# Expert weight loads divided between two issuing engines: even ones by SyncE, odd ones by GpSimd

### Which function is being tuned?

```python
def moe_swiglu(h, router, w_gate, w_up, w_down):     # 8 experts, top 2, expert width 3584
    t = h.reshape(B * S, D)
    logits = (t @ router).astype(jnp.float32)
    top_vals, top_idx = lax.top_k(logits, TOP_K)
    gates = jax.nn.softmax(top_vals, axis=-1)
    combine = jnp.sum(jax.nn.one_hot(top_idx, N_EXPERTS) * gates[..., None], axis=1)
    out = jnp.zeros_like(t)
    for e in range(N_EXPERTS):
        out = out + combine[:, e:e + 1] * swiglu(t, w_gate[e], w_up[e], w_down[e])
    return out.reshape(B, S, D)
```

### What was edited?

The loop over an item's loads becomes a helper that takes the issuing engine, a first load and a step. SyncE issues loads 0, 2, 4, ... and GpSimd, behind its other work, loads 1, 3, 5, ... of the first eight items. Each of the two reads the item's expert number for itself. Items past the eighth, which occur only if an expert has more tokens than its slots hold, are still issued by SyncE alone. The waits and the slots are those of before.

```diff
+        def expert_loads(eng, first, step, e, i):
+            for m in range(first, LOADS, step):
+                n = slot_of(m, i)
+                if isinstance(i, int) and i * LOADS + m < SLOTS:
+                    slot_clear(eng, n)
+                else:
+                    load_used(eng, *load_before(m, i))
+                slot, arrived = slots[n], load_full[n]
+                if m < 2 * DT:
+                    kind, t = ("gate", "up")[m // DT], m % DT
+                    src = a["moe_w_" + kind][0][bass.ds(e, 1), t * P:(t + 1) * P, :].rearrange("o d f -> (o d) f")
+                    eng.dma_start(slot, src).then_inc(arrived, 16)
+                    continue
...
+        def expert_of(eng, n):
+
+            return eng.value_load(item_expert[0:1, n], min_val=0, max_val=E - 1)
+
+        def later_loads(eng, parity):
+
+            eng.wait_ge(order_ready, 1)
+            for n in range(1, E):
+                expert_loads(eng, parity, 2, expert_of(eng, slice(n, n + 1)), n)
...
-            expert_loads(0, 0)
-            sp.wait_ge(order_ready, 1)
-            for n in range(1, E):
-                expert_loads(expert_of(slice(n, n + 1)), n)
-
+            expert_loads(sp, 0, 2, 0, 0)
+            later_loads(sp, 0)
...
                     with sp.Fori(0, E) as n:
-                        expert_loads(expert_of(bass.ds(n, 1)), before_pass + n)
+                        expert_loads(sp, 0, 1, expert_of(sp, bass.ds(n, 1)), before_pass + n)
...
+            expert_loads(pool, 1, 2, 0, 0)
+            later_loads(pool, 1)
```

More of the change, by code:

```diff
@@ L782, in from_bank, with slot_clear @@
             return p[:, 0:PART].rearrange("p (f r) -> p r f", f=QUAD)
+        def slot_clear(eng, n):
+            if n < AREA_SLOTS:
+                last = -(-(n + 1) * SLOT // unit_size)
+                eng.wait_ge(low_done, N_MOE - RAW + last)
+            elif n < AREA_SLOTS + SPLIT:
+                used(eng, N_MOE - SPLIT + n - AREA_SLOTS)
+            elif n < 2 * AREA_SLOTS:
+                used(eng, N_MOE - 1)
+            elif n == 2 * AREA_SLOTS:
+                full(eng, ("oT1", 0))
+            else:
+                full(eng, ("oT1", FT // 2 - 1))
+        def expert_loads(eng, first, step, e, i):
[3 more added lines that the diff above has]
+                    slot_clear(eng, n)
+                else:
+                    load_used(eng, *load_before(m, i))
[5 more added lines that the diff above has]
+                    continue
+                w = a["moe_w_down"][0][bass.ds(e, 1), :, :].rearrange("o (p r) d -> (o p) (r d)", p=P)
+                c0 = (m - 2 * DT) * SLOT
+                if m == LOADS - 1 and parted(i):
+                    eng.dma_start(slot[:, 0:SLOT - D], w[:, c0:c0 + SLOT - D]).then_inc(arrived, 16)
+                    eng.dma_start(slot[:, SLOT - D:SLOT], w[:, c0 + SLOT - D:c0 + SLOT]).then_inc(last_rows_full, 16)
+                    continue
+                eng.dma_start(slot, w[:, c0:c0 + SLOT]).then_inc(arrived, 16)
+        def expert_of(eng, n):
[4 more added lines that the diff above has]
+                expert_loads(eng, parity, 2, expert_of(eng, slice(n, n + 1)), n)
         block = ctx.enter_context(nc.Block())
```

### What does the profiler show before the change?

The page is one execution under the profiler, slowest core; times in us unless marked ns, Lnnn a source line. Parts: engine busy times, 40 slices in busy tenths (PEclk is TensorE's granted clock), DMA queues, the critical chain, the costliest instruction groups (busy, mean ns, idle before and its releaser), DMA issues.

```text
span 1228.3 us, 22470 instructions
## 1 busy us (share of the span) xinstructions
PE 1185.1 (96%) x10156; PEld 615.4 (50%) x10156; DVE 388.0 (32%) x679; ACT 244.9 (20%) x363; POOL 18.1 (1%) x28
## 2 busy tenths in 40 slices
PE   9999999999999999999999997999999799999977
PEld 7888888889877443233333332344323233332322
DVE  5967766567775202002002100200210110021012
ACT  6675444354563010000010010001000000000001
POOL 3000000000110000000000000000000000000000
PEclk9999999999999999999999999999999899999989
DMA  9746664566349799899999999999999999999994
GB/s 313 254 137 193 202 195 132 188 208 205 106 166 402 298 409 366 346 428 426 426 425 426 426 426 425 425 427 425 425 426 427 425 425 426 426 424 427 426 426 169
DMA packets 75312, 419.39 MB, mean 341 GB/s; under 512 B 4406, under 2 KB 38304, under 8 KB 50640
## 3 DMA queue, kind: packets, MB, share of 16 engines
q1 hardware_dynamic: 74592, 416.65, 84.5%
q10 hardware_dynamic: 416, 1.09, 0.3%
q0 software_dynamic: 208, 0.20, 0.1%
HBM read 416.86 MB, written 1.06 MB: 340 GB/s over the span
## 4 chain that ended last, share of the span: by engine, by line
PE 75%; DMA 17%; DVE 4%; issue 2%; ACT 1%; POOL 1%; POOLq 0%; DVEq 0%; SPq 0%
PE bank L1851 74%; DMA late_area<-in_moe_w_up 6%; DMA raw_area<-in_moe_w_up 6%; DMA late_area<-in_moe_w_gate 3%; DMA free_later<-in_moe_w_up 3%; DVE free_later L1437 1%; ACT free_later L1084 1%; DMA free_later<-bias_dram 1%; PE bank L1894 0%; DMA bias_dram<-free_later 0%; DVE split_area L732 0%; DVE free_later L763 0%; DVE peak L1447 0%; POOL split_area L956 0%; POOL free_later L938 0%
## 5 line engine op out<-in xcount | busy, mean ns | idle before, releaser
L1851 PE MATMUL bank<-split_area 128*128 128x512 f32 (+1 forms) x1848 | 331.0, 339 | 1.1 <-DVE split_area L1336 0.8
L1851 PE MATMUL bank<-raw_area,late_area 128*32 128x448 f32 (+2 forms) x2612 | 309.2, 558 | 11.6 <-DMA raw_area<-in_moe_w_up 11.6
L1851 PE MATMUL bank<-late_area 128*32 128x448 f32 (+2 forms) x2576 | 301.7, 554 | 7.4 <-DMA late_area<-in_moe_w_up 6.9
L1851 PEld LDWEIGHTS bank<-split_area 128*128 128x128 f32 x1848 | 283.4, 189 | 42.6 <-issue 4.5
L1851 PEld LDWEIGHTS bank<-raw_area,late_area 128*32 128x32 f32 (+1 forms) x2612 | 102.2, 114 | 209.9 <-issue 202.4
L1851 PEld LDWEIGHTS bank<-late_area 128*32 128x32 f32 (+1 forms) x2576 | 100.8, 113 | 199.8 <-issue 199.2
L1851 PE MATMUL bank<-free_later,late_area 128*32 128x448 f32 (+3 forms) x1340 | 166.8, 563 | 8.8 <-DMA free_later<-in_moe_w_up 8.1
L732 DVE TENSOR_TENSOR split_area<-raw_area,split_area 128x2048 fp32r<-128x2048 f32 (+1 forms) x56 | 122.7, 2195 | 47.3 <-ACT split_area L710 47.3
L710 ACT CAST split_area<-raw_area 128x2048 fp32r<-128x2048 f32 (+1 forms) x59 | 107.9, 1836 | 72.2 <-PE bank L1851 70.1
L1851 PEld LDWEIGHTS bank<-free_later,late_area 128*32 128x32 f32 (+2 forms) x1340 | 55.3, 118 | 115.0 <-issue 107.9
L1736 DVE COPY next_slots<-bank 96x3 f32<-96x3 f32 x8 | 1.2, 156 | 339.8 <-PE bank L1851 339.8
(11 more groups left out here) (202 smaller groups left out, 426.4 us busy)
## 6 DMA issues: line engine op xcount, KB each, us to landing
raw_area<-in_moe_w_gate SPq DMA_DIRECT2D x28, 1792.0 KB, 28.4
late_area<-in_moe_w_up SPq DMA_DIRECT2D x26, 1792.0 KB, 32.4
late_area<-in_moe_w_down SPq DMA_DIRECT2D x26, 1792.0 KB, 34.9
raw_area<-in_moe_w_down SPq DMA_DIRECT2D x25, 1792.0 KB, 35.8
late_area<-in_moe_w_gate SPq DMA_DIRECT2D x24, 1792.0 KB, 28.5
raw_area<-in_moe_w_up SPq DMA_DIRECT2D x24, 1792.0 KB, 29.0
free_later<-in_moe_w_up SPq DMA_DIRECT2D x14, 1792.0 KB, 28.5
free_later<-in_moe_w_gate SPq DMA_DIRECT2D x12, 1792.0 KB, 29.9
```

Of the source, the lines that this page charges most:

```text
L1851: return nc.tensor.matmul(out, lhsT, rhs, start=start, stop=stop, **kw)
```

### How long did it take before?

| what | value |
|---|---|
| median of 3 runs | 1228.89 us (1228.01 to 1229.05) |
| the profiled execution's own time | 1230.08 us |
| its span | 1228.3 us |
| TensorE busy | 1185.1 us (96%) |
| bytes moved | 419.39 MB, mean 341 GB/s |
| queue of SyncE and its share of 16 engines' span | 74592 packets, 416.65 MB, 84.5% |
| queue of GpSimd | 208 packets, 0.20 MB, 0.1% |
| TensorE's waits for loads of expert weights from 395 us on | 26.9 us in total, all but 0.3 for up weights |

### Did it help?

Change in run time: +0.32%.

| | before | with the change |
|---|---|---|
| median of 11 runs each | 1230.79 us (1228.01 to 1232.72) | 1234.06 us (1232.08 to 1235.88) |
| the profiled execution | 1230.08 us, span 1228.3 us | 1235.34 us, span 1233.7 us |

The ratio is 1.0032, with a 95% interval of 1.0024 to 1.0040: slower by about 3.9 us (0.0032 x 1230.79). The medians alone differ by 3.3 us.

A forecast was written before the change was run, and what follows sets the result against it. From about 520 us on, transfers at 426 GB/s were taken to bound the kernel, TensorE nearly as busy. Adding 3 us for later landing of the last up tiles to 1228.9 gave 1232 us, range 1222 to 1245.

The forecast's parts named there:

- slower as the likeliest side: Whole kernel: slower by over 0.2% had chance 0.44, within 0.2% 0.34, faster by over 0.2% 0.22.
- the forecast one: Landing order: with two queues an even and an odd load share the engines; the earlier lands up to 4.3 us later.
- the sum: Whole kernel: 1228.9 us plus 3 us for later landing of the last up tiles, giving 1232 us.
- No byte and no rate is lost or won, and SyncE's issue is not what limits: Whole kernel: the change removes no byte and no matmul; engines stay full at 426 GB/s, and SyncE's issue does not limit.
- a gap hidden by a second queue, the rival to the faster side (1222 us): In 690 us of full transfer: rate up 1%, about 7 us saved; faster by over 0.2% had chance 0.22.
- a loss of 1% by software-made descriptors: Transfers: software-made descriptors costing 1% of the rate would give 1239 us; no chance of its own.
- Seven loads are in flight, so two queues do not run dry: DMA queues: about seven loads in flight, three or four in each of two queues, so the engines should not run dry.
- Of the last two up tiles, waited for together, the odd one shares with the next even load and lands about 2.2 us later, 4.3 us at most: Last wait, ending at 1178.0: nothing lost if the pair lands together, 2.2 us if shared, 4.3 us if one queue leads.
- The bound of 4.3 us: Last two up tiles: the delay if one queue runs ahead by a whole load of 1.835 MB at 426 GB/s.
- All of the delay shows at the last up pair: TensorE's exposed waits are for up weights; the last ends at 1178.0, then 39.2 us without stop, so delay reaches the end.
- A dearer issue on GpSimd does not matter: Load issue: loads already wait 28.4 to 34.9 us from issue to landing, so GpSimd's dearer issue should not starve the engines.

### Why was the prediction right?

The forecast was 1232 us, 3 us over the 1228.9 us then measured for the kernel before, with a range of 1222 to 1245 and slower as the likeliest side. Measured were 1234.06 us and a ratio of 1.0032 (1.0024 to 1.0040), about 3.9 us. The mechanism was the forecast one; that 3 and 3.9 lie so close is partly luck, since the sum had no term for the start of item 0 and none for GpSimd's own queue.

**The main cause is the order of landing in two queues that share full DMA engines.** The rate is 426 GB/s with one queue and with two, and each queue moves half of it (106.29 and 105.98 MB between 600 and 1100 us). An odd load still under way after its even neighbour has landed gives half the rate to the next even load; it lands about 2.9 us later than in one queue, an even one about 1.5 us later (seen in the seventh item: 4.6 and 3.3 us, less 1.7 us by which that run was late from item 0 on). TensorE keeps pace with the transfers within a few per cent, so it waits for these loads, and what is late in the last item is late at the end. With six of the seven later items divided and only the last one in one queue the ratio was 0.9996 (0.9987 to 1.0005), though TensorE was 3.35 us late at the item before; with the last item alone divided it was 1.0097 (1.0082 to 1.0113), at an unchanged rate. So the loss is neither a rate nor a lasting cost of each divided item: most of it is made where the last loads land.

Step by step:

- *No byte and no rate is lost or won, and SyncE's issue is not what limits:* right, by the rate above. Neither a gap hidden by a second queue, the rival to the faster side (1222 us), nor a loss of 1% by software-made descriptors is there. (The 1239 us given for that loss are its 7 us upon the 1232; the 1222 us take 7 from 1229.)
- *Seven loads are in flight, so two queues do not run dry:* right. The engines' share was 1.01 before and after.
- *Of the last two up tiles, waited for together, the odd one shares with the next even load and lands about 2.2 us later, 4.3 us at most:* right in mechanism and nearly in size. The odd loads land 2.9 us later by the sharing. At the last pair itself TensorE went on 6.0 us later in the profile: 1.7 are from item 0, and about 1.4 from a long interval between two landings that comes ahead of the pair with the change and behind it in the profile before, for a reason not shown. The bound of 4.3 us counts one load of lead; it does not hold when a queue starts empty beside one with a backlog. With the last item alone divided the even loads issued from 1110 us on took 34 to 39 us from issue to landing, GpSimd's odd ones 13 to 16, and the kernel lost 12 us.
- *All of the delay shows at the last up pair:* too narrow. With the even loads given to GpSimd and the odd ones to SyncE from item 1 on, the even loads were the later ones, waits appeared at gate and down tiles, and the ratio was 1.0030 (1.0018 to 1.0041) all the same. How much of that is landings is not clean: TensorE was 1.1 us late after item 0's gate tiles there too, and some loads landed 7 us late, more than the sharing gives.
- *A dearer issue on GpSimd does not matter:* mostly right. An issue takes 0.53 us there and 0.33 on SyncE, both hidden. But all loads from item 1 on in GpSimd's one queue gave 1.0017 (1.0008 to 1.0026), about 2 us. Its profile shows 0.3 us of delay up to the last item and another 1.4 us at the last up pair, where again the long interval between landings comes ahead of the pair; the next load lands as before. What makes the ratio stays open, and so does how much of it is in the 3.9 us of the change: by times alone, two queues with item 0 by SyncE (1.0028, 1.0016 to 1.0040) and one GpSimd queue overlap. That two queues land later is shown by the traces: at the fourth item's last up pair TensorE was 3.7 us late with two and 0.4 us with one.

What the forecast did not have is the start of item 0. In the profiled run of the change TensorE paused 2.60 us there instead of 1.69 and began 0.4 us later, its granted clock fell (0.87 from 394 to 407 us, against 1.00), and 1.7 us were lost in all, a part of the 5.4 us between the two spans. A kernel in which no load of item 0 was GpSimd's had a lower clock there as well, and with item 0 alone divided the clock stayed full and the ratio was 1.0011 (1.0002 to 1.0020). So the drop does not need the change, and the difference of two spans overstates what the change costs. How often each kernel has it is not on record, and up to 0.2% may still be due to item 0.

### What carries over to other kernels?

Where one queue already fills the DMA engines and the loads are consumed in order, as here, a second queue added nothing: it divides the rate, so that the loads of one queue land 8.6 us apart instead of 4.3 and the one needed next shares with the one after it. If two issuers are needed for another reason, let the last loads that are waited for be in one queue, and do not start a second queue beside a backlog: what is issued later on it overtakes. And a loss in the middle of a stretch bound by transfers says little of the end: six divided items, late by about 3 us from the third to the seventh, cost nothing that could be measured (0.9996, 0.9987 to 1.0005).

### What did the runs show of the hardware?

- GpSimd's queue and SyncE's share the engines in equal halves under full load (106.29 and 105.98 MB in 500 us), and neither the sum (426 GB/s) nor the engines' share (1.01) changes with the number of queues or the kind of descriptors. With all loads from item 1 on in GpSimd's queue, that queue carried 308.49 MB at the same 426 GB/s.
- An empty queue overtakes a full one at once: with the last item alone divided, 13.4 us from issue to landing on GpSimd's queue beside 36.8 us on SyncE's, for loads of the same size and kind.
- The granted clock near 400 us differed from run to run of nearly the same work: from 394 to 407 us it was 1.00 before, 0.87 with the change, and 0.74 in the kernel that gives GpSimd the even loads from item 1 on and none of item 0.
